# A two-layer decoder trunk on eight cores: the spatial gating's norm factor and offset move behind its product over tokens

### Which function is being tuned?

```python
def chunked_sgu(u, v, ln_g, ln_b, w_s, b_s):
    u = jax.nn.gelu(u)
    v = layer_norm(jax.nn.gelu(v), ln_g, ln_b)
    vc = v.reshape(b, nc, CHUNK, SGU_GROUPS, SGU_GROUP_DIM)
    w = w_s * jnp.tril(jnp.ones((CHUNK, CHUNK), dtype=w_s.dtype))
    mixed = jnp.einsum('gts,bcsgd->bctgd', w, vc) + jnp.transpose(b_s)[None, None, :, :, None]
    return u * mixed.reshape(b, s, SGU_W)
...
        q, k, v, su, sv = jnp.split(x @ ab_w_in[j], splits, axis=-1)
        att = sliding_window_sink_attention(q, k, v, ab_sinks[j])     # rotary on q and k first
        sgu = chunked_sgu(su, sv, sgu_ln_g[j], sgu_ln_b[j], sgu_w_s[j], sgu_b_s[j])
        mix = jnp.concatenate([att, sgu], axis=-1) @ ab_w_out[j]
    x = layer_norm(ALPHA * x + mix, ln_g[i, 1], ln_b[i, 1])
```

### What was edited?

The product over tokens now takes v only normalised (v_scaled), without the norm's factor (gain) and offset (rest). The row sums of the gating's weights are made once by TensorE, in step 16 of the first feed-forward, as 16 products with a column of ones; VectorE turns them, in step 17, into rest = offset x row sum + bias. In the mixer the output is u x gain x product + u x rest. The product over tokens moves ahead of output slab 0, the turn of the gating's output ahead of slab 1, ScalarE scales both groups of v ahead of the attention's high part, and VectorE splits slab out + 1 ahead of the attention's low part and slab out + 2 behind the gating.

```diff
+        ones = sb("ones", [P, 1])
...
+        gain, rest = sgu_gain[:, 0:HALF], sgu_gain[:, HALF:2 * HALF]
...
-        v_scaled, v_chain, v_normed_E, v_normed_M, gelu_u = (sem(n) for n in ("v_scaled", "v_chain", "v_normed_E",
-                                                                              "v_normed_M", "gelu_u"))
+        v_scaled, gelu_u = sem("v_scaled"), sem("gelu_u")
+        ones_ready, rows_summed, rest_ready = sem("ones_ready"), sem("rows_summed"), sem("rest_ready")
...
         ADDED_BANKS = (7, 2)
         OUT_BANKS = ((3, 5), (3, 4))
         PLE_BANKS, GATE_BANKS = ((4, 5), (4, 1)), (0, 6)
+        ROWS_BANK, ROWS_AT = 4, 16
         PLE_GROUP = ("M", "O")
 
         Q_BANK, SU_BANK, KV_BANKS, SV_BANKS = 6, 7, {"E": 4, "M": 2}, {"E": 5, "M": 3}
...
             for g in "EM":
                 nc.gpsimd.memset(vz[g][:, :, :], 0.0).then_inc(setup_ready, 1)
             nc.gpsimd.memset(czT[:, :, :], 0.0).then_inc(setup_ready, 1)
+            nc.gpsimd.memset(ones[:, :], 1.0).then_inc(ones_ready, 1)
 
             pool.wait_ge(mixer_loaded, 16 * N_MIXER)
             for g in "EM":
...
                 nc.gpsimd.tensor_tensor(spatial[g][0:n, :, :], spatial[g][0:n, :, :],
                                         smask[g][0:n, :].unsqueeze(1).broadcast_to([n, GROUPS, MAIN]),
                                         ALU.mult).then_inc(spatial_ready, 1)
-
-            pool.wait_ge(v_scaled, 1)
-            nc.gpsimd.tensor_tensor(sv["E"][:, :], sv["E"][:, :], sgu_gain[:, 0:HALF], ALU.mult).then_inc(v_chain, 1)
-            pool.wait_ge(v_chain, 1)
-            nc.gpsimd.tensor_tensor(sv["E"][:, :], sv["E"][:, :], sgu_gain[:, HALF:2 * HALF], ALU.add).then_inc(v_normed_E, 1)
 
         @block.scalar
         def _(act):
...
                                          bias=shift[g][0:n, :]).then_inc(v_scaled, 1)
 
                 scale_v(0, "E")
+                scale_v(1, "M")
                 act.wait_ge(pv_done, 1)
                 nc.scalar.activation(inner_quad(o_hi, 0), tiles(PV_BANK, PER, MAIN), ACT.Copy).then_inc(attT_hi, 1)
-                scale_v(1, "M")
                 split_to(out + 2)
                 act.wait_ge(sgu_turned, 1)
                 nc.scalar.activation(inner_quad(o_hi, 1), tiles(SGUT_BANK, PER, MAIN), ACT.Copy).then_inc(sguT_hi, 1)
...
                 dve.wait_ge(p_hi_ready, 1)
                 low(p_lo[:, :], p_raw[:, :], p_hi[:, :], p_lo_ready)
 
+            def gate_rest():
+
+                m = MAIN
+                rest3 = rest[0:m, :].rearrange("p (g e) -> p g e", g=GROUPS)
+                dve.wait_ge(rows_summed, 1)
+                link(nc.vector.tensor_tensor(rest3, rest3, bank[ROWS_BANK][0:m, 0:GROUPS].unsqueeze(2).broadcast_to([m, GROUPS, GROUP_DIM]),
+                                             ALU.mult))
+                nc.vector.tensor_tensor(rest3, rest3, sbias[0:m, :].unsqueeze(2).broadcast_to([m, GROUPS, GROUP_DIM]),
+                                        ALU.add).then_inc(rest_ready, 1)
+
             def first_ffn():
                 def inner_low(f):
                     dve.wait_ge(wide_hi, f + 1)
...
 
                     if 7 <= f < 7 + len(preparations):
                         preparations[f - 7]()
+                    if f == ROWS_AT + 1:
+                        gate_rest()
                     if f > 0:
                         inner_low(f - 1)
                     dve.wait_ge(wide_summed, 2 * f + 2)
...
                 for i, g in enumerate("EM"):
                     dve.wait_ge(sgu_std, i + 1)
                     scale_and_shift(g, sgu_scale)
+                split_to(out + 1)
                 dve.wait_ge(attT_hi, 1)
                 low(inner_quad(o_lo, 0), tiles(PV_BANK, PER, MAIN), inner_quad(o_hi, 0), attT_lo)
-                dve.wait_ge(v_scaled, 2)
-                v = sv["M"][0:m, :]
-                link(nc.vector.tensor_tensor(v, v, sgu_gain[0:m, 0:HALF], ALU.mult))
-                nc.vector.tensor_tensor(v, v, sgu_gain[0:m, HALF:2 * HALF], ALU.add).then_inc(v_normed_M, 1)
+
+                dve.wait_ge(gelu_u, 1)
+                dve.wait_ge(rest_ready, 1)
+                u, own = su[0:m, :], mixed[0:m, :]
+                nc.vector.scalar_tensor_tensor(out=own, in0=u, scalar=MIX_SCALE, in1=gain[0:m, :], op0=ALU.mult, op1=ALU.mult)
+                link(nc.vector.scalar_tensor_tensor(out=u, in0=u, scalar=MIX_SCALE, in1=rest[0:m, :], op0=ALU.mult, op1=ALU.mult))
+                dve.wait_ge(mixed_done, 1)
+                link(nc.vector.tensor_tensor(own, own, bank[MIX_BANK][0:m, :], ALU.mult))
+                nc.vector.tensor_tensor(own, own, u, ALU.add).then_inc(sgu_ready, 1)
                 split_to(out + 2)
-
-                dve.wait_ge(mixed_done, 1)
-                mix3 = mixed[0:m, :].rearrange("p (g e) -> p g e", g=GROUPS)
-                link(nc.vector.tensor_tensor(mix3, bank[MIX_BANK][0:m, :].rearrange("p (g e) -> p g e", g=GROUPS),
-                                             sbias[0:m, :].unsqueeze(2).broadcast_to([m, GROUPS, GROUP_DIM]), ALU.add))
-                dve.wait_ge(gelu_u, 1)
-                nc.vector.scalar_tensor_tensor(out=mixed[0:m, :], in0=mixed[0:m, :], scalar=MIX_SCALE, in1=su[0:m, :],
-                                               op0=ALU.mult, op1=ALU.mult).then_inc(sgu_ready, 1)
                 dve.wait_ge(sguT_hi, 1)
                 low(inner_quad(o_lo, 1), tiles(SGUT_BANK, PER, MAIN), inner_quad(o_hi, 1), sguT_lo)
                 split_to(out + 3)
...
                 keep_warm(FIRST_BEFORE_TURN, FIRST_IDLE_BANK)
                 turn_x("M", 0, FIRST_X_BANKS, lambda: keep_warm(BETWEEN_TURNS, FIRST_IDLE_BANK))
 
+            def row_sums():
+
+                pe.wait_ge(ones_ready, 1)
+                pe.wait_ge(spatial_ready, 2)
+                for grp in range(GROUPS):
+                    for g in "EM":
+                        n = TOK[g]
+                        last = nc.tensor.matmul(bank[ROWS_BANK][0:MAIN, grp:grp + 1], spatial[g][0:n, grp, :], ones[0:n, :],
+                                                start=(g == "E"), stop=(g == "M"))
+                last.then_inc(rows_summed, 1)
+
             def first_ffn():
 
 
...
                             last = nc.tensor.matmul(bank[b][:, 0:WIN], w_lo[SLOT[f]][:, c], x_hi[:, k, :],
                                                     start=False, stop=(k == DT - 1))
                         last.then_inc(slab_used if i else gate_done, 1)
+                    if f == ROWS_AT:
+                        row_sums()
                 first_down()
 
             def ffn(layer, half, refresh, late=None):
...
                         last = nc.tensor.matmul(bank[PV_BANK][:, 0:QT * m], vz[grp][0:n, g, :], probsT[grp][0:n, g, :],
                                                 start=(g == 0 and grp == "E"), stop=(g == KV - 1 and grp == "M"))
                 last.then_inc(pv_done, 1)
+                for i, g in enumerate("EM"):
+                    n = TOK[g]
+                    pe.wait_ge(v_scaled, i + 1)
+                    for grp in range(GROUPS):
+                        c = slice(grp * GROUP_DIM, (grp + 1) * GROUP_DIM)
+                        last = nc.tensor.matmul(bank[MIX_BANK][0:m, c], spatial[g][0:n, grp, :], sv[g][0:n, c],
+                                                start=(g == "E" and grp == 0), stop=(g == "M" and grp == GROUPS - 1))
+                last.then_inc(mixed_done, 1)
                 pe.wait_ge(attT_lo, 1)
                 out_slab(out, 0, 4, banks, "M", main_parts, start=False)
-
-                pe.wait_ge(v_normed_E, 1)
-                pe.wait_ge(v_normed_M, 1)
-                pe.wait_ge(spatial_ready, 2)
-                for grp in range(GROUPS):
-                    c = slice(grp * GROUP_DIM, (grp + 1) * GROUP_DIM)
-                    for g in "EM":
-                        n = TOK[g]
-                        last = nc.tensor.matmul(bank[MIX_BANK][0:m, c], spatial[g][0:n, grp, :], sv[g][0:n, c],
-                                                start=(g == "E"), stop=(g == "M"))
-                last.then_inc(mixed_done, 1)
-                out_slab(out + 1, 1, 4, banks, "M", main_parts, start=False)
                 pe.wait_ge(sgu_ready, 1)
                 for j in range(PER):
                     last = turn(bank[SGUT_BANK][:, j * m:(j + 1) * m], mixed[0:m, j * P:(j + 1) * P], m)
                 last.then_inc(sgu_turned, 1)
+                out_slab(out + 1, 1, 4, banks, "M", main_parts, start=False)
                 pe.wait_ge(sguT_lo, 1)
                 for d in (2, 3):
                     out_slab(out + d, d, 4, banks, "M", main_parts, start=False)
```

### What does the profiler show before the change?

One profiled execution on the slowest core, in us unless ns is written; L12 is line 12 of the kernel. 1 busy time (PEld: TensorE's weight loads), 2 busy tenths in 40 slices (PEclk: granted clock), 3 DMA queues, 4 the chain that ended last, 5 costly groups with the idle time before them and its releaser, 6 DMA issues.

```text
span 609.2 us, 7930 instructions; the slowest of 8 cores (604.3 to 609.2 us)
## 1 busy us (share of the span) xinstructions
PE 581.2 (95%) x3115; PEld 426.2 (70%) x3115; DVE 484.9 (80%) x522; ACT 412.5 (68%) x484; POOL 7.9 (1%) x14
## 2 busy tenths in 40 slices
PE   8999999999999989999999899999999988888996
PEld 8999999999977746556655455656565575555663
DVE  2759877764368878889888698989779999899895
ACT  3756566552358766777874767777757579799774
POOL 1002000000000010000000000000000000000000
PEclk9999999999999999999999999999999999799999
DMA  8989999956569656999999999999999999999930
GB/s 241 329 274 317 332 334 318 324 209 219 212 232 325 211 198 199 313 328 342 346 335 346 330 337 344 338 345 331 324 345 349 337 342 323 331 339 347 344 115 19
DMA packets 27254, 180.10 MB, mean 296 GB/s; under 512 B 4813, under 2 KB 5135, under 8 KB 5585
## 3 DMA queue, kind: packets, MB, share of 16 engines
q1 hardware_dynamic: 27217, 179.59, 87.7%
HBM read 179.31 MB, written 0.26 MB: 295 GB/s over the span
## 4 chain that ended last, share of the span: by engine, by line
PE 65%; DVE 17%; ACT 8%; SPq 4%; DMA 3%; issue 2%; ACTq 0%; DVEq 0%
DVE w_lo L789 13%; PE bank L1230 12%; PE bank L1231 12%; PE bank L1232 12%; PE bank L1452 8%; PE bank L1409 5%; ACT w_hi L465 5%; PE bank L1454 4%; SPq L412 3%; DMA started<-starts 3%; PE bank L1411 2%; PE bank L1521 2%; PE bank L1367 2%; PE bank L1239 1%; PE bank L1315 1%
## 5 line engine op out<-in xcount | busy, mean ns | idle before, releaser
L789 DVE TENSOR_TENSOR w_lo<-raw,w_hi 128x2048 fp32r<-128x2048 f32 x162 | 366.3, 2287 | 40.8 <-ACT w_hi L465 40.0
L465 ACT ACTIVATE w_hi<-raw 128x2048 fp32r<-128x2048 f32 x162 | 304.6, 1908 | 11.8 <-PE bank L1232 8.9
L1230 PE MATMUL bank<-w_hi,x_parts 128*66 128x512 f32 (+3 forms) x268 | 106.4, 397 | 1.0 <-DVE w_lo L789 1.0
L1452 PE MATMUL bank<-x_parts,w_hi 128*128 128x388 f32 x352 | 103.5, 364 | 1.3 <-DVE w_lo L789 0.9
L1231 PE MATMUL bank<-w_lo,x_parts 128*66 128x512 f32 (+3 forms) x268 | 103.7, 387 | 0.0
L1232 PE MATMUL bank<-w_hi,x_parts 128*66 128x512 f32 (+3 forms) x268 | 103.7, 387 | 0.0
L1454 PE MATMUL bank<-x_parts,w_lo 128*128 128x194 f32 x352 | 89.3, 254 | 0.0
L1452 PEld LDWEIGHTS bank<-x_parts,w_hi 128*128 128x128 f32 x352 | 66.4, 189 | 2.1 <-DVE w_lo L789 1.4
L1454 PEld LDWEIGHTS bank<-x_parts,w_lo 128*128 128x128 f32 x352 | 67.3, 191 | 0.0
L1230 PEld LDWEIGHTS bank<-w_hi,x_parts 128*66 128x66 f32 (+1 forms) x268 | 37.6, 140 | 25.3 <-DVE w_lo L789 3.1
L1232 PEld LDWEIGHTS bank<-w_hi,x_parts 128*66 128x66 f32 (+1 forms) x268 | 37.3, 139 | 23.4
(11 more groups left out here) (183 smaller groups left out, 591.1 us busy)
## 6 DMA issues: line engine op xcount, KB each, us to landing
raw<-weights SPq DMA_DIRECT2D x169, 1024.0 KB, 15.8
x<-xT SPq DMA_DIRECT2D x1, 776.0 KB, 8.0
sgu_gain<-sgu_gb SPq DMA_DIRECT2D x1, 512.0 KB
spatial_E<-sgu_wT SPq DMA_DIRECT2D x1, 264.0 KB
outT<-x SPq DMA_DIRECT2D x2, 128.0 KB, 2.0
spatial_M<-sgu_wT SPq DMA_DIRECT2D x1, 136.1 KB
p_raw<-pT SPq DMA_DIRECT2D x1, 132.0 KB
cst<-consts SPq DMA_DIRECT2D x1, 68.0 KB
```

The source lines that it names most:

```text
L465: nc.scalar.activation(w_hi[:, ring(n), :], raw[SLOT[n]][:, :], ACT.Copy).then_inc(hi_ready, 1)
L789: nc.vector.tensor_tensor(w_lo[SLOT[n]][:, :], raw[SLOT[n]][:, :], w_hi[:, s, :].bitcast(F32), ALU.subtract).then_inc(lo_ready, 1)
L1230: nc.tensor.matmul(out, a_hi, w_hi[:, ring(n), c], start=start, stop=False)
L1452: nc.tensor.matmul(bank[b][:, 0:2 * WIN], w_hi[:, f % RING, c], x_parts[:, k, :, :].rearrange("p s t -> p (s t)"), start=(k == 0), stop=False)
```

### How fast was the old version?

| | |
|---|---|
| time, median | 610.12 us (lowest 609.18) |
| profiled execution | 611.06 us, span of its slowest core 609.2 us |
| spans of the eight cores | 604.3 to 609.2 us |
| TensorE busy | 581.2 us (95%) |
| VectorE busy | 484.9 us (80%) |
| ScalarE busy | 412.5 us (68%) |
| GpSimd busy | 7.9 us (1%) |
| chain that ended last | PE 65%, DVE 17%, ACT 8%, SPq 4%, DMA 3% |

### What did the forecast say?

The prediction took TensorE to bound the kernel where the change acts, busy 40.0 of 40 us in the first feed-forward. Row sums of 1.4 us plus 1 us of mixer gave 612.5 us, range 609.5 to 615.5.

### Did it help?

The edit cost 0.67% of the run time.

The changed kernel took 613.25 us in the median (612.95 to 614.45) against 609.73 us for the kernel before; its time was 1.0067 of that before, with a 95% interval of 1.0055 to 1.0079. It is slower by 3.5 us by the medians and by about 4 us by the ratio. The prediction was 612.5 us in a range of 609.5 to 615.5.

The account below looks back on a forecast made before the run.

Parts of the forecast that it names:

- 1.4 us of row sums: First feed-forward: the 16 row-sum products add their own time on busy TensorE, 1.0 to 1.9 us, likeliest 1.4.
- 1 us of mixer: Mixer: last product ends near 232.2 us, against 231.1 before at full clock, so about 1 us lost, clock effects aside.
- the strongest way to the other side: Whole kernel: the low clock is not met again on the slowest core and row sums cost 1 us, giving 609.3 us.
- VectorE's two operations in the feed-forward: First feed-forward: the gain's two VectorE operations fit into slack, VectorE being busy 28.8 of 40 us.
- The split in front of the low part: Mixer: VectorE waits until about 217.7 us, splits until 220.0, low part at 220.4 instead of 215.6; TensorE idles about 3.4.
- The clock in the mixer: Mixer: before's last product, at 232.9 us, would end near 231.1 at full clock; another fall likely, worth some 1.8 us.

### Why was the prediction right?

The main cause of the slower time is two costs on TensorE's path: the 16 row-sum products in the first feed-forward, where TensorE has no idle time, and VectorE's split of an output slab that was put ahead of the attention's low part, so that TensorE waited 3.3 us and then met the low clock. Without the products the kernel took 609.63 us, with the split alone put back behind the gating 609.06, with both edits 605.62, against 613.25 for the whole change and 609.1 to 609.7 for the kernel before.

- **The total.** The forecast was 612.5 us, from 1.4 us of row sums and 1 us of mixer; measured were 613.25 us. The direction and both places were right. As a rise, 2.4 us were forecast, and the mean span rose by 3.7; the row sums make up the difference. The time named as the strongest way to the other side, 609.3 us without a new fall of the clock, doesn't follow from the forecast's own terms: 610.12 plus 1 us of row sums plus 1 us of mixer less 1.8 us of clock is 610.3, and 609.3 leaves the mixer out.
- **Row sums: the place right, the size too small.** The step was: TensorE is busy 40.0 of 40 us there, so the products add their own time, 1.0 to 1.9 us, likeliest 1.4, since one column would be cheaper than 64. They took 1.9 us, the top of that: a product with one column cost as much as one with 64. On top came a cost that the sum didn't have. On 10 of the 16 cores in the two profiled kernels with the row sums (the changed one, and the one with the split put back) the granted clock fell from 1.00 to 0.50 within 2 us of the products; on those cores the up products of the feed-forward took 106.8 us from first to last, on the other six 105.5, and on the 24 cores of the three without them (the kernel before and two with the products left out), none of which fell, 103.3. So the products cost 2.2 us without a fall and 3.5 with one; in the mean of the changed kernel 2.8, twice the 1.4 of the forecast.
- **VectorE's two operations in the feed-forward: right that they cost nothing.** The forecast put them into slack, since VectorE was busy 28.8 of 40 us; with the products left out and the two operations kept, the up products took 103.3 us, against 103.5 before.
- **The split in front of the low part: right, nearly to the tenth.** The forecast had VectorE waiting for ScalarE to round the slab, then splitting it, and TensorE idle for 3.4 us. The trace shows VectorE waiting 3.40 us, splitting for 2.29, and TensorE waiting 3.32 us. Put back behind the gating, the split left the mixer at 20.6 us instead of 24.4.
- **The clock in the mixer: the fall came, but the price of before's was wrong.** The forecast took 1.8 us off the kernel before for its low clock, to say that at full clock the last output product would end 1 us later after the change. In fact the cores of before with a fall took 23.8 and 23.9 us through the mixer (from the first product with the attention's values to the next feed-forward) and the six others 23.1 to 23.2: the fall cost 0.7 us, since TensorE at full clock waited 0.7 us for a split there. The waits of the kernel before between 222 and 230.5 us, on a core without a fall (core 1; us in total, times, longest), show that wait:

```profile
PE bank L1230 <- DVE w_lo L789: 0.7, 1, 0.7
```

  After the change all 8 cores fell, where 2 had fallen before, and slab 0, behind a wait of 3.3 us on every core, took 4.4 us as a mean instead of 2.8. Less these 1.6 us, the mixer of the changed kernel would take 22.8 us instead of 24.4; that is an estimate, since no core of it went through at full clock. The 20.6 us with the split put back, plus the wait of 3.3 us, less the 1.1 us that TensorE waits there instead, give 22.8 too. So at full clock the change would leave the mixer 0.4 us shorter than the 23.2 us of before, and not 1 us longer: the wait for the split used up nearly all that the move won, and the low clock behind it made the 1.0 us of loss. That the forecast had 1 us for the mixer was luck: it named the wait and the fall rightly, but put the loss down to the wait, and the fall at nothing beyond the one of before.
- **What the move itself is worth.** With the split behind the gating and no row sums, the kernel took 605.62 us, 0.9944 of before, but it leaves out a part of the gating's result (the offset times the row sums). The rest of the change, which is factor and offset taken off the path to the product over tokens together with the new order of the products, shortens the mixer by 2.8 us (23.3 to 20.6); the two were not tried apart. The change gave this away by the order of one split, and the row sums cost it a second time. How much of it remains with the row sums made in another place was not tried.

### What carries over to other kernels?

When work is moved off the path, look at what stands ahead of the new path in each engine's own program: one slab's split of 2.3 us, waiting for another engine, cost 3.8 us here (2.2 of waiting, about 1.6 of low clock behind it), more than the 2.8 us that the rest of the change won. Work that is "small" by its output is not small on a saturated engine: price a product of few columns by what the trace shows for products with the same weights, not by its columns. And price the stretch behind a wait or behind very small products at the lower clock too, but read first, from a core that did not fall, whether the engine waited there anyway.

### What did the runs show of the hardware?

- Products with one moving column were as dear as products with 64: the 16 row sums took 94.96 to 96.85 us, 0.118 us each, and the product over tokens, with the same weights and 64 columns, took 218.83 to 219.84 us for its first 8 (up to the next group's start), 0.126 us each. The trace shows two weight loads and two products for each of them. The Trainium skill, page "TensorE: Matmul & The Clock Gate", section "LDWEIGHTS (loading the stationary operand)", gives a load's time as its columns divided by 1.2, in ns; by that, as an estimate, 32 loads of 66 columns take 1.76 us. The trace agrees nearly: 1.89 us for the 16 products with their 32 loads. Other rows point the same way: at 128 moving columns, 16 products with weights of 66 columns took 1.00 us (212.39 to 213.39 us on core 0 of the changed kernel), 0.063 us each, and 8 with weights of 128 columns 0.94 us (566.28 to 567.22 us on core 7), 0.118 us each. The turns don't follow it: four of them, with 128 columns loaded for each, took 0.22 us (228.37 to 228.59 us on core 7).
- The granted clock fell from 1.00 to 0.50 without any idle time of TensorE: it was busy 2.00 of every 2 us from 94 to 100 us, with single-column products from 94.96 to 96.85 us. Without those products none of 24 cores fell there, with them 10 of 16 did; what in them brings the fall is not shown. The Trainium skill, the same page, section "HAM oscillation — how this bites in real kernels", puts such falls down to idle gaps of TensorE; by that the row sums would cost their 1.9 us alone. The mixer agrees in kind (3.32 us of wait, then the low clock on all eight cores; without the wait 1.00 throughout), the feed-forward doesn't. And waits alone don't settle it: in the kernel before, TensorE's waits ahead of its falls are the same on all eight cores (2.3 us in two waits for low parts and 0.5 us for the gating), and two of them fell.
